# Ranks by blockwise transpositions, gathers that read the token table, and one-hot rows on three engines

**Profile.** The page is one execution under the profiler, slowest core; times in us unless marked ns, Lnnn a source line. Parts: engine busy times, 40 slices in busy tenths (PEclk is TensorE's granted clock), DMA queues, the critical chain, the costliest instruction groups (busy, mean ns, idle before and its releaser), DMA issues.

```text
span 1573.1 us, 32663 instructions
## 1 busy us (share of the span) xinstructions
PE 1479.4 (94%) x13888; PEld 936.6 (60%) x13888; DVE 528.6 (34%) x1113; ACT 394.1 (25%) x577; POOL 183.1 (12%) x244
## 2 busy tenths in 40 slices
PE   7999999999999999999993899999999999999980
PEld 3444445555554554455452777777777777777750
DVE  3860036535445554454458211111111111111114
ACT  4121035455445544222441100000000000000004
POOL 2011000110010011011101111111111111111110
PEclk9999999999999999999996999999999999999995
DMA  6132142133113234435582959999999999999958
GB/s 235 41 107 87 60 139 77 67 116 108 68 60 130 71 132 143 167 123 200 191 312 107 359 177 331 357 370 365 369 367 371 365 366 371 368 362 360 361 195 334
DMA packets 74688, 349.44 MB, mean 222 GB/s; under 512 B 9320, under 2 KB 22120, under 8 KB 62176
## 3 DMA queue, kind: packets, MB, share of 16 engines
q1 hardware_dynamic: 56624, 288.31, 48.9%
q0 software_dynamic: 17392, 58.18, 12.4%
q10 hardware_dynamic: 576, 1.59, 0.3%
HBM read 285.30 MB, written 62.75 MB: 221 GB/s over the span
## 4 chain that ended last, share of the span: by engine, by line
PE 51%; DVE 3%; DMA 3%; ACT 2%; issue 1%; DVEq 0%; SPq 0%; POOLq 0%; ACTq 0%
PE bank L2013 23%; PE bank L2031 13%; PE bank L1830 7%; PE bank L1899 2%; DMA wup<-w 2%; PE bank L1986 2%; PE bank L1917 1%; PE bank L1911 1%; ACT junk L1093 1%; PE bank L2046 0%; PE bank L1773 0%; DMA x_dram<-mid,sidx 0%; DVE wide L1378 0%; DVE early L1573 0%; PE bank L1782 0%
## 5 line engine op out<-in xcount | busy, mean ns | idle before, releaser
L1681 PE MATMUL bank<-wide,mid 128*128 128x512 f32 x960 | 422.1, 594 | 0.9 <-issue 0.9
L2013 PEld LDWEIGHTS bank<-xgT,wup 128*64 128x64 f32 (+1 forms) x7680 | 384.4, 141 | 28.1 <-issue 20.7
L2013 PE MATMUL bank<-xgT,wup 128*64 128x96 f32 (+4 forms) x7680 | 391.5, 255 | 4.1 <-ACT xgT L1058 1.9
L1681 PEld LDWEIGHTS bank<-wide,mid 128*128 128x128 f32 x960 | 179.4, 190 | 213.3 <-issue 212.6
L2031 PE MATMUL bank<-wide,hidT 128*128 128x512 f32 x512 | 225.6, 593 | 1.7 <-DVE mid L1614 1.7
L2031 PEld LDWEIGHTS bank<-wide,hidT 128*128 128x128 f32 x512 | 94.8, 190 | 109.6 <-issue 107.1
L1605 DVE TENSOR_TENSOR hidT<-sil,bank 128x512 f32<-128x512 f32 x30 | 20.6, 687 | 336.7 <-PE bank L2013 267.3
L1830 PE MATMUL bank<-early,mid 128*128 128x512 f32 x288 | 126.9, 595 | 2.2 <-issue 2.2
L1614 DVE TENSOR_SCALAR mid<-bank,gate_of 128x512 f32<-128x512 f32 x64 | 48.1, 751 | 192.1 <-PE bank L2031 192.1
L1076 ACT ACTIVATE sil<-bank 128x512 f32<-128x512 f32 x30 | 17.9, 597 | 373.8 <-PE bank L2013 373.8
L820 POOL DMA_INDIRECT x_dram<-mid,sidx x32 | 48.6, 1518 | 525.2 <-DVE gidx L1591 474.1
(11 more groups left out here) (256 smaller groups left out, 1259.7 us busy)
## 6 DMA issues: line engine op xcount, KB each, us to landing
wup<-w SPq DMA_DIRECT2D x64, 2048.0 KB, 16.7
wide<-w SPq DMA_DIRECT2D x32, 2048.0 KB, 10.3
u_dram<-ustage POOLq DMA_DIRECT2D x60, 256.0 KB, 2.3
rin<-u_dram SPq DMA_DIRECT2D x60, 256.0 KB, 4.5
mid<-w_in SPq DMA_DIRECT2D x23, 512.0 KB, 3.8
wide<-x_t SPq DMA_DIRECT2D x12, 512.0 KB, 11.6
mix_dram<-mixst POOLq DMA_DIRECT2D x24, 256.0 KB, 2.6
mid<-x_all SPq DMA_DIRECT2D x12, 512.0 KB, 5.4
```

The lines of the kernel that those rows point to most:

```text
L1681: last = pe.matmul(PROJ[u % 3][:, :], wsec[:, slot, k, :], nT[:, k, g * GT:(g + 1) * GT], start=(k == 0), stop=(k == KT - 1))
L2013: last = pe.matmul(target[c0:c0 + wide_tile, at:at + rows], weights[:, s, k, f * P + c0:f * P + c0 + wide_tile], xgT[:, k, 0:rows], start= ...
```

**Starting point.**

| what | before |
|---|---|
| median of 3 runs | 1575.77 us |
| the profiled execution: its own time, its span | 1574.74 us, 1573.1 us |
| last picks to the slots' parts (840.59 to 859.03): VectorE busy, TensorE busy | 16.56 and 1.59 of 18.44 us |
| one-hot rows to the token table (859.03 to 868.40): VectorE, GpSimd, ScalarE busy | 8.84, 7.58 and 0.00 of 9.37 us |
| token table to the first transposition (868.40 to 878.30): TensorE busy, its granted clock | 6.91 of 9.90 us, 0.66 |
| TensorE's last gate product ends; the first transposition of gathered rows starts | 878.04; 878.30 |
| the weights' load that waits for the first gather is issued | 876.66 |
| ScalarE's table load ahead of the experts' first Silu | 1.28 us |
| expert stage (880.82 to 1520.00): TensorE busy, its granted clock | 635.86 of 639.18 us, 1.00 |

**Computes.**

```python
    flat_e = expert_id.reshape(A).astype(jnp.int32)
    order = jnp.argsort(flat_e)
    ...
    counts = jnp.zeros((N_EXPERTS,), jnp.int32).at[flat_e].add(1)
    ...
    slot_tok = jnp.full((n_blocks * EXPERT_BLOCK,), T, jnp.int32).at[dest].set(tok_sorted)
    ...
    def expert_block(args):
        toks, e = args
        xb = x_pad[toks]
        h = jax.nn.silu(xb @ w1[e]) * (xb @ w3[e])
        return h @ w2[e]
```

**Change tried.** The ranks were one comparison of all pairs of experts, 32 x 32 elements in each partition, and one sum over them. Now the 32 counts, which are the same in all partitions, are turned in blocks of 32 x 32, each partition compares the counts with its own, sums, and the sums are turned back. Of the 24 plain one-hot rows GpSimd makes 9 (it made 12), ScalarE 9 (none before; each as the absolute value of a difference and then the positive part of one minus it), and VectorE 6 (12 before). The first two gathers read their indices from the token table itself, and no longer from the copies that VectorE made for them. The register loads of the number of blocks on GpSimd and VectorE stand further back in their programs.

```diff
@@ -81,6 +81,14 @@
         return P
     r = b if b < BIG_BLOCKS else (NE - b // 2 if b % 2 else b // 2 + 1)
     return [rows for first, rows in CAPACITY if first <= r][-1]
+
+HOT_BY = ("pool", "act", "pool", "dve", "act", "pool", "act", "dve")
+
+
+def hot_by(c, engine):
+
+    return HOT_BY[c % len(HOT_BY)] == engine
+
 
 C_MIX, C_SCALE, C_GAIN, C_LB = 0, KT, KT + POOLS, KT + POOLS + 1
 C_N = C_LB + 4 * HEADS
@@ -293,7 +301,8 @@
         BANKED = (FT - 1) * ROWS
         junk = sb(blockwise, "junk", [P, D])
         ymore = junk
-        above = junk[:, 0:NE * NE].rearrange("p (e j) -> p e j", j=NE)
+        above = junk[:, 0:NE]
+        turned = junk[:, NE:2 * NE]
         fss = sb(blockwise, "fss", [P, 3, NT])
         blockwise.pop_all().close()
         experts.pop_all().close()
...
@@ -788,27 +797,30 @@
             pool.wait_ge(before_filled, 2)
             pool.memset(first_tile[:, :, 0:1], 0.0)
             pool.affine_select(out=before[:, :], in_=before[:, :], compare_op=ALU.is_ge, fill=0.0,
-                               base=0, pattern=[[-1, P]], channel_multiplier=1).then_inc(ranks_ready, 1)
+                               base=0, pattern=[[-1, P]], channel_multiplier=1).then_inc(before_filled, 1)
 
 
             pool.wait_ge(parts_ready, 1)
-            for c in range(0, 2 * NT, 2):
-                pool.tensor_scalar(hot[:, c, :], lane[:, :], parts[:, 1, c:c + 1], None,
-                                   ALU.is_equal).then_inc(hotrow_ready, 1)
+            for c in range(2 * NT):
+                if hot_by(c, "pool"):
+                    pool.tensor_scalar(hot[:, c, :], lane[:, :], parts[:, 1, c:c + 1], None,
+                                       ALU.is_equal).then_inc(hotrow_ready, 1)
 
 
             pool.wait_ge(routed, 1)
             for s in range(2):
                 pool.wait_ge(xn_stored[s], 8 * NT)
                 pool.wait_ge(x1_stored[s], 8 * NT)
-            used = pool.value_load(blocks_over[0:1, 0:1], min_val=0, max_val=MAX_OVER) + MAIN_BLOCKS
-
             def gather_rows(b, s):
                 rows = capacity(b)
-                pool.wait_ge(gidx_ready, b + 1)
+                index = gidx[0:rows, s:s + 1]
+                if isinstance(b, int) and b < 2:
+                    index = token_of[0:rows, b:b + 1]
+                else:
+                    pool.wait_ge(gidx_ready, b - 1)
                 pool.sem_inc(pool_turn, 1)
                 pool.indirect_dma_start(out=xg[0:rows, s, :], out_offset=None, in_=xn_dram[:, :],
-                                        in_offset=bass.IndirectOffsetOnAxis(ap=gidx[0:rows, s:s + 1], axis=0)
+                                        in_offset=bass.IndirectOffsetOnAxis(ap=index, axis=0)
                                         ).then_inc(xg_loaded[s], 16)
 
             def add_outputs(b, s):
@@ -849,6 +861,7 @@
             gather_rows(1, 1)
             gather_rows(2, 0)
             gather_rows(3, 1)
+            used = pool.value_load(blocks_over[0:1, 0:1], min_val=0, max_val=MAX_OVER) + MAIN_BLOCKS
             add_outputs(0, 0)
             gather_rows(4, 0)
             for i in range(BIG_BLOCKS):
@@ -1048,6 +1061,13 @@
             act.activation(grp[:, :, :], grp[:, :, :], ACT.Exp).then_inc(gexp_done, 1)
             act.wait_ge(gexp_ready, 4)
             act.activation(top[:, 1, :], top[:, 1, :], ACT.Exp).then_inc(gexp_done, 1)
+
+            act.wait_ge(parts_ready, 1)
+            for c in range(2 * NT):
+                if hot_by(c, "act"):
+                    chain.link(act.activation(hot[:, c, :], lane[:, :], ACT.Abs, scale=-1.0, bias=parts[:, 1, c:c + 1]))
+                    act.activation(hot[:, c, :], hot[:, c, :], ACT.Relu, scale=-1.0, bias=ones[:, 0:1]
+                                   ).then_inc(hotact_ready, 1)
 
             act.wait_ge(routed, 1)
             used = act.value_load(blocks_over[0:1, 0:1], min_val=0, max_val=MAX_OVER) + MAIN_BLOCKS
...
@@ -1494,9 +1514,11 @@
 
             link(dve.scalar_tensor_tensor(out=counted[:, :], in0=count, scalar=float(NE), in1=expert_rank[:, :],
                                           op0=ALU.mult, op1=ALU.add))
-            link(dve.tensor_tensor(above[:, :, :], counted[:, :].unsqueeze(1).to_broadcast([P, NE, NE]),
-                                   counted[:, :].unsqueeze(2).to_broadcast([P, NE, NE]), ALU.is_gt))
-            link(dve.tensor_reduce(rank[:, :], above[:, :, :], axis=AX.X, op=ALU.add))
+            link(dve.transpose(turned[:, :], counted[:, :]))
+            link(dve.tensor_scalar(above[:, :], counted[:, :], turned[:, 0:1], None, ALU.is_gt))
+            link(dve.tensor_reduce(turned[:, 0:1], above[:, :], axis=AX.X, op=ALU.add))
+            link(dve.tensor_copy(above[:, :], turned[:, 0:1].to_broadcast([P, NE])))
+            link(dve.transpose(rank[:, :], above[:, :]))
             link(dve.tensor_scalar(turn[:, 0, :], rank[:, :], 2.0, -2.0, ALU.mult, ALU.add))
             link(dve.tensor_scalar(turn[:, 1, :], rank[:, :], -2.0, float(2 * NE + 1), ALU.mult, ALU.add))
             link(dve.tensor_scalar(turn[:, 2, :], rank[:, :], float(BIG_BLOCKS - 1), None, ALU.min))
@@ -1568,7 +1590,7 @@
 
             for c in range(2 * NT):
                 t = c % NT
-                if c % 2:
+                if hot_by(c, "dve"):
                     dve.tensor_scalar(hot[:, c, :], lane[:, :], parts[:, 1, c:c + 1], None, ALU.is_equal)
                 dve.tensor_scalar(hotb[:, c, :], lane[:, 0:nb], parts[:, 0, c:c + 1],
                                   token_id[:, t:t + 1], ALU.is_equal, ALU.mult).then_inc(hot_ready, 1)
@@ -1581,13 +1603,10 @@
             dve.wait_ge(routed, 1)
 
 
-            used = dve.value_load(blocks_over[0:1, 0:1], min_val=0, max_val=MAX_OVER) + MAIN_BLOCKS
-
             def next_rows(b, s):
 
-                if not (isinstance(b, int) and b < 2):
-                    dve.wait_ge(xg_loaded[s], b * 8 - 8 * s)
-                    dve.wait_ge(xgT_ready, 2 * b - 2)
+                dve.wait_ge(xg_loaded[s], b * 8 - 8 * s)
+                dve.wait_ge(xgT_ready, 2 * b - 2)
                 dve.tensor_copy(gidx[:, s:s + 1], token_of[:, ds(b, 1)]).then_inc(gidx_ready, 1)
 
             def hidden(b, s):
@@ -1622,16 +1641,15 @@
                                       gate_more[0:MORE_ROWS, :], None,
                                       ALU.mult).then_inc(ymore_copied, 1)
 
-            next_rows(0, 0)
             dve.tensor_tensor(token_more[:, :], slot_free[:, MORE_COLUMN:MORE_COLUMN + 1],
                               slot_free[:, MORE_COLUMN + 1:MORE_COLUMN + 2], ALU.min).then_inc(more_known, 1)
-            next_rows(1, 1)
 
             for c in range(2 * NT):
                 j, t = divmod(c, NT)
                 dve.tensor_scalar(hotg[:, c, :], lane[:, 0:nb], parts[:, 0, c:c + 1],
                                   gate[:, t, j:j + 1], ALU.is_equal, ALU.mult).then_inc(hotg_ready, 1)
             next_rows(2, 0)
+            used = dve.value_load(blocks_over[0:1, 0:1], min_val=0, max_val=MAX_OVER) + MAIN_BLOCKS
             dve.wait_ge(gates_summed, 1)
             link(dve.tensor_copy(gate_of[:, :], bank[7][:, 0:nb]))
             dve.tensor_tensor(gate_more[:, :], gate_of[:, MORE_COLUMN:MORE_COLUMN + 1],
@@ -1958,8 +1976,10 @@
             pe.matmul(bank[3][0:1, 0:nb], bsum[:, 0:1], ident[:, 0:nb], start=True, stop=True).then_inc(bexp_turned, 1)
             for c in range(2 * NT):
                 pe.wait_ge(hot_ready, c + 1)
-                if c % 2 == 0:
-                    pe.wait_ge(hotrow_ready, c // 2 + 1)
+                if hot_by(c, "pool"):
+                    pe.wait_ge(hotrow_ready, sum(hot_by(b, "pool") for b in range(c + 1)))
+                if hot_by(c, "act"):
+                    pe.wait_ge(hotact_ready, sum(hot_by(b, "act") for b in range(c + 1)))
                 last = by_column_tile(bank[2], nb, hot[:, c, :], hotb[:, c, :], c == 0, c == 2 * NT - 1)
             last.then_inc(tokens_summed, 1)
```

More of the change, by code:

```diff
@@ L368, in trunk_program @@
         before_filled = sem("before_filled")
-        ranks_ready = sem("ranks_ready")
         gexp_ready = sem("gexp_ready")
@@ L376, in trunk_program @@
         hotrow_ready = sem("hotrow_ready")
+        hotact_ready = sem("hotact_ready")
         tokens_summed = sem("tokens_summed")
@@ L1463, in _ @@
             chain.start()
-            dve.wait_ge(ranks_ready, 1)
+            dve.wait_ge(before_filled, 3)
             residual(NT - 2, 0, meanwhile=best_group)
```

**Effect.** About level: a run takes 0.27% less time than it did.

The changed kernel takes 1571.66 us (median of 8 runs, 1569.23 to 1573.99); the kernel before took 1576.21 us beside it (8 runs, 1573.69 to 1577.21). The ratio is 0.9973 with a 95% interval from 0.9963 to 0.9984: 4.3 us less, with 2.5 and 5.8 us at the ends of the interval. The profiled execution took 1573.26 us, with a span of 1571.5 us.

A forecast was written before the change was run, and what follows sets the result against it. The prediction took the serial routing chain to set the end, with TensorE busy 635.9 of 639.2 us in the expert stage behind it. Savings of 1.4 + 1.15 + 0.95 = 3.5 us gave 1572.3 us, range 1569.9 to 1574.6.

The forecast's parts named there:

- this chain's time goes to the end in full: Routing stage, last token tile to first expert: a serial chain, so time taken out comes off the end; the expert stage only moves.
- Ranks: Routing, VectorE: two operations of 1.23 and 1.22 us give way to five of about 0.22 us; about 1.4 us saved.
- One-hot rows: One-hot stage, paced by VectorE: six plain rows instead of twelve at 0.19 us each; 1.15 us less.
- ScalarE was forecast to need at most 0.76 us a row: One-hot stage: two ScalarE passes a row, at most 6.8 us for nine against VectorE's 6.6 us; it just keeps up.
- The rival in which each row pays for a table load: One-hot stage: nine ScalarE rows each pay a 1.28 us load; stage 18.4 us, not 8.1; near 1583.7 us; slower: chance 0.05.
- Behind the token table: Token table to first gate row, 1.18 us: the register load moves behind the gate rows, which TensorE follows; 0.95 us less.
- That the first gather lands before TensorE is through the gate products: After the token table: the first gather starts sooner and lands before TensorE finishes following the gate rows, at 878.04.
- That TensorE's clock can add or take a microsecond: Gate rows: the clock stood at half through most of them, which can add or take a microsecond.

**Why the prediction came true, and the step of it that failed.**

The main cause: the serial chain from the experts' counts to the first expert product became 3.27 us shorter (37.90 us before, 34.63 after), and this chain's time goes to the end in full. The second half is shown by a kernel with 10.06 us of useless rank operations put into the chain, which took 10.1 us longer, known to about 2.7 us. The measured gain is 4.3 us with an interval from 2.5 to 5.8 us, which holds the 3.27 us; whether the remaining microsecond is real is not settled, and no trace shows a place for it.

- Ranks: 1.4 us were forecast, since two operations of 1.2 us go and five of 0.22 us come. Measured from the counts to the first use of the ranks: 2.76 us before, 1.44 after, so 1.32 us. The transpositions of 128 x 32 values, for which no row had stood, took 0.21 us each. With this part alone in the kernel before the stretch was 1.45 us.
- One-hot rows: 1.15 us were forecast, six plain rows of VectorE at 0.19 us. Measured: 1.04 us, with the whole change and with this part alone. ScalarE was forecast to need at most 0.76 us a row and just to keep up; it needed 6.65 us for nine, 0.74 us a row, and finished 0.44 us before VectorE, whose rows took 7.08 us (858.41 to 865.49) and not the 6.6 us that the forecast gave them without a row. The rival in which each row pays for a table load did not happen: ScalarE's groups in the changed kernel from 780 to 880 us (count, busy us, mean ns, idle time before) hold two loads, one ahead of the exponentials (L1061), one ahead of Silu (L1093), and none for L1068 or L1069:

```profile
L1069 ACT ACTIVATE early<-early,ones 128x128 f32<-128x128 f32 x9 | 3.6, 402 | 0.3
L1068 ACT ACTIVATE early<-lane,parts 128x128 f32<-128x128 f32 x9 | 3.5, 388 | 17.1 <-DVE parts L1588 17.1
...
L1061 ACT ACT_TABLE_LOAD x1 | 1.3, 1283 | 0.0
L1093 ACT ACT_TABLE_LOAD x1 | 1.3, 1283 | 0.0
```

  The Trainium skill, page "ScalarE: Activation LUTs", section "Table sets: the hidden batching unit", says that tables are loaded as named sets and that cheap functions such as relu and abs stand in every set. This trace agrees: 18 passes of the two functions, 0 loads.
- Behind the token table (the list of the tokens of every block): 0.95 us were forecast, because VectorE's register load moves away, its 24 gate rows start sooner and TensorE, which makes 192 small products of them ahead of the first transposition, follows them to the end. This is the step that failed. The size was right: the first transposition came 9.21 us after the table and not 10.11 us, 0.90 us less. The reason was not. With VectorE's register load alone put back into the changed kernel, the gate rows started 0.97 us later, and the first transposition came 9.00 us after the table, not later at all; TensorE's clock, at full a microsecond sooner there, made some 0.6 us of that.

  TensorE does not simply follow the gate rows. While GpSimd's first gathers run beside it, it falls to some four products in 0.73 us, and comes back to full pace, without gaps, 4.2 to 4.4 us after the first gather's start, in all nine traces that have gathers beside the products, whether its own first product lay 3.8 or 5.5 us back. With the gathers moved behind these products the slow stretch was gone and TensorE was done 6.15 us after the table, where it needed 9.06 us. Gate rows that start later are caught up behind the slow stretch; a gather that starts later (GpSimd's register load put back, 0.75 us) finds more products done ahead of it, 84 and not 58, and also costs nothing (9.08 us).

  The change moved the gate rows and the gather forward by 1.1 us each. With both late the first transposition came 10.1 to 10.4 us after the table in three traces, with both early 9.2 to 9.3 us in three (9.4 us in a fourth, with the index copies back and the gather 0.27 us later), and with one of them late 9.0 and 9.1 us, one trace each: the microsecond is lost when both are late, and either one early saves it. By these two traces the earlier gate rows would have been enough, as forecast, but so would the earlier gather, for which the forecast has no term; that 0.95 and 0.90 us agree is partly luck. Why the gathers slow TensorE down stays open: in that stretch it waits for nothing that the profile shows, and it comes back 0.6 to 0.8 us after GpSimd's third gather instruction ends, while the gathered rows are still being transferred.
- That the first gather lands before TensorE is through the gate products held: the weights' load that waits for it was issued 1.3 us before the first transposition in the changed kernel, and 1.6 us before it in the kernel before.
- That TensorE's clock can add or take a microsecond was right in kind, with about half the size: in the changed kernel with VectorE's register load put back the earlier rise from half (1.2 GHz) to full (2.4 GHz) gave 0.6 us, and in the kernel before with the new one-hot rows alone a later one cost 0.5 us in the first transpositions (eight took 1.59 us, and 1.08 us at full clock).

**What to carry to other kernels.**

Where one engine waits for the next, short stretches read to a tenth of a microsecond can forecast a change of 0.3%, as they did here for the ranks and the one-hot rows, and the stretches of two traces show more than the spans, which moved by more than a microsecond in places that were not touched. A start is not an end: before a saving at the head of a stretch is put into the sum, ask what paces the middle of it, and where an engine works in small pieces with nothing to wait for, look for a cause outside its program and test it by moving the other engines' work. Two delays in parallel branches may each be free alone and cost their length together, so undo them one at a time and both.

**What the runs showed of the hardware that was not expected.**

Indirect gathers issued by GpSimd slow TensorE's stream of small products (128 x 66, stationary blocks of 32 columns): three to five products every 0.73 us, for about 2.2 us, until 4.2 to 4.4 us after the first gather's start, which is 0.6 to 0.8 us after the end of the third gather instruction. The transfer of the gathered rows alone does not slow them: it held the DMA engines 88% busy from 872.1 to 874.3 us of the changed kernel, with the products back at full pace. The same products ran at 34 a microsecond (141 in 4.12 us, the granted clock mostly at half) without gathers beside them. The cost here is 2.9 us of the gate sums (9.06 and 6.15 us after the table, about half a microsecond of it the clock), nearly as much as the whole change took out; in this order it cannot simply be taken out, since the first transposition needs the gathered rows.

A register load on VectorE held its gate rows back by 0.97 us, and one on GpSimd its gather by 0.75 us. A plain one-hot row of 128 x 128 values costs 0.19 us in VectorE's stream, 0.64 us on GpSimd (9 in 5.72 us) and 0.74 us in two passes on ScalarE.
